# Paddings that move the stationary operands of the projections to other places modulo 512 bytes

## The chip, the cores and the metric

The kernel runs on one core of one Trainium2 chip. The metric is the time of the whole kernel on the device in microseconds, the median of three runs. Matrix products run on TensorE (PE in the profile; its weight loads are shown as PEld), elementwise work on VectorE (DVE), ScalarE (ACT) and GpSimd (POOL), and the loads of weights are issued from SyncE's queue (SP).

## The reference, cut to what matters

Two transformer blocks for a sequence of 256 tokens and a model width of 1024, in float32. The first has a wide input projection, a gated delta rule, a sparse attention, an output projection and a squared-ReLU MLP of width 4096; the second has an input projection, retention, forgetting attention, a cross attention over 256 memories and a gated MLP of width 2816. What this case is about are the projections, products of 256 rows with a weight matrix:

```python
proj = h @ w_in
x = x + merged @ w_out
x = x + jnp.square(jax.nn.relu(h2 @ w_mlp_up)) @ w_mlp_down
...
kv = rmsnorm(mem, g_mem) @ w_xkv
h = h + (jax.nn.silu(hn @ w_gate[l]) * (hn @ w_up[l])) @ w_down[l]
```

## The kernel before, in words

All projections read their weights from HBM in chunks of 512 rows by up to 512 columns (1 MB). A chunk lands in one of four slots of `raw`; ACT rounds it to the 32-bit format float32r (`w_hi`, L1269), DVE (for a few chunks POOL) writes the rest `raw - w_hi` as `w_lo` (L1822), in place of `raw`: both names have the same address. The activations are split in the same way: `s_hi` and `s_lo` hold the transposed rows of the current stage, `hT_hi` and `hT_lo` the 4096 hidden values of the first MLP, `h2_hi` and `h2_lo` the 2816 of the second. Each product in full is the sum of three float32r products: hi by hi, hi by lo, lo by hi.

In `mm` (L476) the weights move and the activations are stationary: each matmul (L496) first loads 128 columns of an activation (512 bytes of each partition) into the array and then streams 512 columns of `w_hi` or `w_lo` (in a few blocks 300, 260 or 256 columns). A pair of two k-tiles by two row tiles gives four matmuls of each of the three kinds, so twelve per pair and 24 per chunk. In the up projection of the first MLP (`up`, L990) the roles are turned round: 128 columns of the weights are stationary, and 256 columns of `s_hi` or `s_lo` move. `mm(B_DN...)` (L1031, L1032) uses `hT_hi`, `hT_lo` as stationary operands, `mm(B_D2...)` (L1244 to L1247) `h2_hi`, `h2_lo`, and all other calls `s_hi`, `s_lo`. Transposes and the small products of the mixers are float32, not float32r.

The order of the work is written out by hand: each engine has its own list, and semaphores tie them. SP's queue waits with a load only until the chunk four places before has been used up (`mm_done`); four chunks are thus in flight.

Tensors are placed one after the other by `sb` (L111), each at the next multiple of 32 bytes. Worked out from their sizes, all in bytes modulo 512 of a partition:

| tensor | lines | place before | distance from the weights |
|---|---|---|---|
| `raw`/`w_lo`, `w_hi` | 161 to 164 | 128 | 0 |
| `s_hi`, `s_lo` | 165, 166 | 128, 128 | 0, 0 |
| `x`, `cst` | 167, 168 | 128, 128 | 0, 0 |
| `mix1`, `mix2` | 193, 200 | 192 | 64 |
| `hT_hi`, `hT_lo` | 196, 197 | 192, 192 | 64, 64 |
| `h2_hi`, `h2_lo` | 204, 205 | 192, 192 | 64, 64 |

`mix1`, the `hT` pair, `mix2` and the `h2` pair lie over each other; they are live at different times. A slot of the weights is 8192 bytes and a row of it 2048, a k-tile of the activations is 1024 bytes and a row tile 512, so every operand of a float32r product begins at the place of its tensor, modulo 512.

Of the kernel before, what the change touches and what calls it, by code (L numbers as in the profile page):

```python
# [5 lines left out]
F32 = mybir.dt.float32  # L6
# [5 lines left out]
P = 128  # L12
# [92 lines left out]
def build(nc, x_in, norm_mix_g, w_in, conv_w, a_log, dt_bias, gdn_norm_g, q_norm_g, k_norm_g, w_out,  # L105
# [4 lines left out]
    with ctx:  # L110
        def sb(name, shape, dt=F32, stack=None):  # L111
            return (stack or ctx).enter_context(nc.sbuf_tensor(name, shape, dt))
# [49 lines left out]
            pass  # L162
        w_lo = sb("w_lo", [P, SLOTS, CK, NCOL], F32R)
        w_hi = sb("w_hi", [P, SLOTS, CK, NCOL], F32R)
        s_hi = sb("s_hi", [P, KT, SEQ], F32R)
        s_lo = sb("s_lo", [P, KT, SEQ], F32R)
        x = sb("x", [P, NT, D])
        cst = sb("cst", [P, C_N])
# [24 lines left out]
        ar = sb("mix1", [P, MIXER], F32, a1)  # L193
        a1.close()
        a2 = ExitStack()
        hT_hi = sb("hT_hi", [P, DFF // P, SEQ], F32R, a2)
        hT_lo = sb("hT_lo", [P, DFF // P, SEQ], F32R, a2)
        hid = sb("hid", [P, 2, 4, SEQ], F32, a2)
        a2.close()
# [2 lines left out]
        a3.close()  # L202
        a4 = ExitStack()
        h2_hi = sb("h2_hi", [P, DFF2 // P, SEQ], F32R, a4)
        h2_lo = sb("h2_lo", [P, DFF2 // P, SEQ], F32R, a4)
        hid2 = sb("hid2", [P, NT, NCOL], F32, a4)
        sg2 = sb("sg2", [P, 2, NT, NCOL], F32, a4)
# [2567 lines left out]
```

How the kernel before makes its waits and increments, by code:

```python
            def load(b, c, i=None):  # L397
                n = blocks[b]["chunk0"] + c
                kn, width = chunk_shape(b, c)
                slot = n % SLOTS
                if n >= SLOTS:
                    sp.wait_ge(sem("mm_done"), at(n - SLOTS + 1, 4, i))
                rows = blocks[b]["w"][CK * P * c:CK * P * c + kn * P]
                src = rows[:, bass.ds(at(blocks[b]["col"], 2 * NCOL, i), width)]
                sp.dma_start(raw[:, slot, 0:kn, 0:width], src.rearrange("(k p) n -> p k n", p=P))\
                    .then_inc(sem(f"loaded{slot}"), 16)
# [1 line left out]
            def base_first():  # L409
                sp.wait_ge(sem("gdn_at"), 2)
                for m in range(NB):
                    cut_base(sp, m, 0)
# [1 line left out]
            def base_second():  # L415
                sp.wait_ge(sem("gdn_at"), 4)
                for m in range(0, NB, 2):
                    cut_base(sp, m, 1)
                sp.wait_ge(sem("base_cut"), 16 * 2 * NB)
                sp.dma_start(BU, base_u.rearrange("m n j i -> (m n) j i")).then_inc(sem("base_cut"), 16)
# [1 line left out]
            def base_return():  # L422
                sp.wait_ge(sem("base_solved"), 1)
                sp.dma_start(base_x[0].rearrange("m n j i -> (m n) j i"), BX).then_inc(sem("base_kept"), 16)
                sp.wait_ge(sem("base_kept"), 16)
                sp.wait_ge(sem("base_zero"), 2)
# [162 lines left out]
            def operands(banks):  # L589
# [1 line left out]
                    if e >= 3:  # L591
                        pe.wait_ge(sem("relu"), 6)
                    if e >= 7:
```

## Time and profile before

| | |
|---|---|
| median of 3 runs | 905.42 us (905.3 to 905.61) |
| span of the profiled execution | 903.6 us |
| PE busy | 892.1 us, 99% |
| PEld busy | 763.9 us, 85% |
| DVE, ACT, POOL busy | 586.7, 447.5, 113.0 us |
| the chain that ended last, on PE | 87% |
| HBM read | 147.59 MB |

The span runs from the first to the last instruction of one profiled execution; the timed runs are 1.8 us longer (905.42 against 903.6), start and end outside the span. A row of matmuls gives a mean duration that is longer than the distance between two starts, since matmuls are pipelined: what counts is the distance, which the timeline and the chain give as a stretch divided by its count.

### The profile page before, as it was taken

How to read it: one execution, taken by the hardware profiler on the slowest of the kernel's cores; microseconds unless marked ns; L12 is line 12 of the kernel's file. 1: busy time of each engine (PE TensorE's matmuls, PEld its weight loads, DVE VectorE, ACT ScalarE, POOL GpSimd, SP SyncE). 2: the span in 40 equal slices, each digit the busy share in tenths (PEclk: the TensorE clock that was granted, in tenths of full speed). 3: DMA queues.
4: the chain of work that ended last, by engine and by line, in shares of the span. 5: the costliest groups of instructions: out<-in, count | busy, mean ns of one | idle time of the engine just before them, and what ended most of it. 6: DMA issues, size and time to landing. Idle time of an engine off the chain costs nothing.

```text
span 903.6 us, 12630 instructions
## 1 busy us (share of the span) xinstructions
PE 892.1 (99%) x5035; PEld 763.9 (85%) x5035; DVE 586.7 (65%) x850; ACT 447.5 (50%) x631; POOL 113.0 (13%) x84
## 2 busy tenths in 40 slices
PE   8999999999999999999999999999999999999998
PEld 6887787888978999988888889888888888889886
DVE  5378978996786566654355747977785565554542
ACT  6265546864535555533345336646554544445430
POOL 0431225655110000000000002100100000000200
PEclk9999999999999999999999999999999999999999
DMA  8874542434235555555558635523542565555562
GB/s 300 202 240 154 172 140 94 130 116 122 87 115 166 186 184 181 183 189 190 190 183 283 203 102 188 177 103 115 168 138 93 177 195 186 186 163 158 187 214 70
DMA packets 83554, 149.74 MB, mean 166 GB/s; under 512 B 8480, under 2 KB 16208, under 8 KB 83376
## 3 DMA queue, kind: packets, MB, share of 16 engines
q1 hardware_dynamic: 80352, 144.55, 49.6%
q10 hardware_dynamic: 2528, 3.63, 1.1%
q0 software_dynamic: 624, 0.87, 0.8%
q8 instruction: 35, 0.57, 0.3%
q14 instruction: 15, 0.12, 0.0%
HBM read 147.59 MB, written 1.44 MB: 165 GB/s over the span
## 4 chain that ended last, share of the span: by engine, by line
PE 87%; DVE 7%; DMA 3%; ACT 1%; issue 1%; POOL 0%; SPq 0%; DVEq 0%; ACTq 0%; POOLq 0%
PE gemm L496 64%; PE mixbank L990 5%; PE gemm L990 5%; DMA raw<-in_w_in_dram 2%; DVE w_lo L1822 2%; PE mixbank L559 1%; PE mixbank L656 1%; PE mixbank L681 1%; DMA x<-in_x_dram 1%; PE mixbank L851 1%; PE mixbank L1162 1%; DVE mix L1943 1%; PE gemm L1190 1%; PE mixbank L667 1%; ACT w_hi L1269 1%
## 5 line engine op out<-in xcount | busy, mean ns | idle before, releaser
L1822 DVE TENSOR_TENSOR w_lo<-raw,w_hi 128x2048 fp32r<-128x2048 f32 (+3 forms) x131 | 284.8, 2182 | 188.3 <-ACT w_hi L1269 188.0
L1269 ACT ACTIVATE w_hi<-raw 128x2048 fp32r<-128x2048 f32 (+3 forms) x140 | 255.2, 1832 | 176.8 <-DMA raw<-in_w_in_dram 52.6
L496 PE MATMUL gemm<-w_hi,s_hi 128*128 128x512 f32 (+3 forms) x784 | 209.0, 386 | 0.9 <-issue 0.6
L496 PE MATMUL gemm<-w_lo,s_hi 128*128 128x512 f32 (+3 forms) x784 | 201.9, 377 | 1.1 <-DVE w_lo L1822 1.1
L496 PE MATMUL gemm<-w_hi,s_lo 128*128 128x512 f32 (+3 forms) x784 | 201.7, 377 | 0.0
L496 PEld LDWEIGHTS gemm<-w_lo,s_hi 128*128 128x128 f32 x784 | 142.6, 188 | 29.1 <-DVE w_lo L1822 1.8
L496 PEld LDWEIGHTS gemm<-w_hi,s_lo 128*128 128x128 f32 x784 | 142.7, 188 | 27.6
L496 PEld LDWEIGHTS gemm<-w_hi,s_hi 128*128 128x128 f32 x784 | 139.5, 188 | 26.8 <-issue 2.2
L2635 POOL TENSOR_TENSOR sm<-sm 128x2 f32<-128x2 f32 (+5 forms) x13 | 22.0, 1696 | 458.7 <-DVE sm L1866 302.8
L2629 POOL TENSOR_TENSOR w_lo<-raw,w_hi 128x2048 fp32r<-128x2048 f32 x9 | 41.3, 4605 | 157.8 <-ACT w_hi L1269 157.8
L1286 ACT ACTIVATE mix<-gemm,sm 128x512 f32<-128x512 f32 (+2 forms) x25 | 16.3, 652 | 53.8 <-PE gemm L496 53.8
L990 PE MATMUL mixbank<-s_hi,w_hi 128*128 128x256 f32 x128 | 36.2, 283 | 0.0
L990 PE MATMUL mixbank<-s_hi,w_lo 128*128 128x256 f32 x128 | 36.2, 283 | 0.0
L990 PE MATMUL mixbank<-s_lo,w_hi 128*128 128x256 f32 x128 | 36.2, 283 | 0.0
L496 PE MATMUL gemm<-w_lo,hT_hi 128*128 128x512 f32 x128 | 35.6, 396 | 0.0
L496 PE MATMUL gemm<-w_hi,hT_hi 128*128 128x512 f32 x128 | 35.5, 396 | 0.0
L496 PE MATMUL gemm<-w_hi,hT_lo 128*128 128x512 f32 x128 | 35.5, 395 | 0.0
L990 PE MATMUL gemm<-s_hi,w_hi 128*128 128x256 f32 x128 | 34.0, 284 | 0.0
L990 PE MATMUL gemm<-s_hi,w_lo 128*128 128x256 f32 x128 | 33.9, 283 | 0.0
L990 PE MATMUL gemm<-s_lo,w_hi 128*128 128x256 f32 x128 | 33.9, 283 | 0.0
L2058 DVE SCALAR_TENSOR_TENSOR mix<-mixbank,cw,mix 128x255 f32<-128x255 f32 (+2 forms) x72 | 29.0, 473 | 3.7 <-ACT mix L1419 3.7
L496 PEld LDWEIGHTS gemm<-w_hi,hT_lo 128*128 128x128 f32 x128 | 24.1, 188 | 5.8
(352 smaller groups left out, 1163.4 us busy)
## 6 DMA issues: line engine op xcount, KB each, us to landing
raw<-in_w_in_dram SPq DMA_DIRECT2D x40, 1024.0 KB, 5.2
raw<-in_w_mlp_up_dram SPq DMA_DIRECT2D x16, 1024.0 KB, 5.7
raw<-in_w_mlp_down_dram SPq DMA_DIRECT2D x16, 1024.0 KB, 5.1
raw<-in_w_gate_dram SPq DMA_DIRECT2D x10, 1024.0 KB, 5.1
raw<-in_w_up_dram SPq DMA_DIRECT2D x10, 1024.0 KB, 5.1
raw<-in_w_down_dram SPq DMA_DIRECT2D x10, 1024.0 KB, 5.1
raw<-in_w_out_dram SPq DMA_DIRECT2D x8, 1024.0 KB, 5.1
raw<-in_w_xkv_dram SPq DMA_DIRECT2D x8, 1024.0 KB, 5.1
```

Source lines behind the costliest of these rows:

```text
L496: return nc.tensor.matmul(G[b % 2][t][:, 0:width], lhs, rhs, start=kt == 0 and not (low_x or low_w), stop=kt == blk["kt"] - 1 and (low_x i ...
L559: last = nc.tensor.transpose(M[q][:, (2 * kk + t) * P:(2 * kk + t + 1) * P], src(2 * q + kk, t), ident)
L656: last = nc.tensor.matmul(M[g % 2][:, j * ns:(j + 1) * ns], qq[:, P * t:P * t + P], kk[:, 0:ns], start=e == 0, stop=e == len(parts) - 1)
L667: last = nc.tensor.transpose(M[2][:, c * P:(c + 1) * P], exps[:, g % 2, c * P:(c + 1) * P], ident)
L681: last = nc.tensor.matmul(outs[k % len(outs)][:, j * width:(j + 1) * width], exps_turned[:, g % 2, (j * per + s) * P:][:, 0:P], values(h, ...
L990: return nc.tensor.matmul(UP_BANKS[b % 2][f][:, 0:SEQ], w, (s_lo if low_x else s_hi)[:, kt, :], start=kt == 0 and not (low_x or low_w), st ...
L1269: nc.scalar.activation(w_hi[:, n % SLOTS, 0:kn, 0:width], raw[:, n % SLOTS, 0:kn, 0:width], ACT.Copy)\
L1286: nc.scalar.activation(dst, G[b % 2][0][:, 0:blocks[b]["n"]], ACT.Copy, scale=scale).then_inc(sem("ev0"), 1)
L1822: V.tensor_tensor(w_lo[:, s, 0:kn, 0:width], raw[:, s, 0:kn, 0:width], w_hi[:, s, 0:kn, 0:width].bitcast(F32), ALU.subtract)\
L2058: ins = V.scalar_tensor_tensor(y, M[CONV_BANK[s]][:, SEQ * j:SEQ * j + SEQ - tap], cw[:, 3 - tap, ct:ct + 1], y, ALU.mult, ALU.add)
L2629: pool.tensor_tensor(w_lo[:, s, 0:kn, 0:width], raw[:, s, 0:kn, 0:width], w_hi[:, s, 0:kn, 0:width].bitcast(F32), ALU.subtract)\
L2635: pool.tensor_tensor(dst, src, MHALF[:, 0:n], ALU.pow).then_inc(sem("root"), 1)
```

## The change

Five tensors that nothing reads or writes are declared between the others, so that everything behind them moves. No instruction is added, removed or put elsewhere.

```diff
         w_hi = sb("w_hi", [P, SLOTS, CK, NCOL], F32R)
+        sb("phase_s_hi", [P, 64])
         s_hi = sb("s_hi", [P, KT, SEQ], F32R)
+        sb("phase_s_lo", [P, 72])
         s_lo = sb("s_lo", [P, KT, SEQ], F32R)
...
+        sb("phase_hT_hi", [P, 72], F32, a2)
         hT_hi = sb("hT_hi", [P, DFF // P, SEQ], F32R, a2)
+        sb("phase_hT_lo", [P, 16], F32, a2)
         hT_lo = sb("hT_lo", [P, DFF // P, SEQ], F32R, a2)
...
         h2_hi = sb("h2_hi", [P, DFF2 // P, SEQ], F32R, a4)
+        sb("phase_h2_lo", [P, 56], F32, a4)
         h2_lo = sb("h2_lo", [P, DFF2 // P, SEQ], F32R, a4)
```

The paddings are 256, 288, 288, 64 and 224 bytes. Distances from the weights modulo 512 after the change, worked out from them: `s_hi` 256, `s_lo` 32, `x` and `cst` 32, `mix1` and `mix2` 96, `hT_hi` 384, `hT_lo` 448, `h2_hi` 96, `h2_lo` 320. The weights stay where they are.

## Rows read from the trace of the kernel before

**Rows 1.** Page, parts 1, 2 and 4: busy time, TensorE's granted clock, chain that ended last.
```profile
PE 892.1 (99%) x5035; PEld 763.9 (85%) x5035; DVE 586.7 (65%) x850; ACT 447.5 (50%) x631; POOL 113.0 (13%) x84
...
PEclk9999999999999999999999999999999999999999
...
PE 87%; DVE 7%; DMA 3%; ACT 1%; issue 1%; POOL 0%; SPq 0%; DVEq 0%; ACTq 0%; POOLq 0%
...
PE gemm L496 64%; PE mixbank L990 5%; PE gemm L990 5%; DMA raw<-in_w_in_dram 2%; DVE w_lo L1822 2%; PE mixbank L559 1%; PE mixbank L656 1%; PE mixbank L681 1%; DMA x<-in_x_dram 1%; PE mixbank L851 1%; PE mixbank L1162 1%; DVE mix L1943 1%; PE gemm L1190 1%; PE mixbank L667 1%; ACT w_hi L1269 1%
```

**Rows 2.** Groups of PE by form: xcount | busy us, mean ns | idle before.
```profile
L496 PE MATMUL gemm<-w_hi,s_lo 128*128 128x512 f32 x688 | 185.8, 390 | 0.0
...
L496 PE MATMUL gemm<-w_hi,hT_lo 128*128 128x512 f32 x128 | 35.5, 395 | 0.0
L990 PE MATMUL gemm<-s_hi,w_hi 128*128 128x256 f32 x128 | 34.0, 284 | 0.0
...
L496 PE MATMUL gemm<-w_hi,h_lo 128*128 128x512 f32 x88 | 24.6, 395 | 0.0
...
L496 PE MATMUL gemm<-w_hi,s_lo 128*128 128x300 f32 x32 | 5.7, 299 | 0.0
...
L496 PE MATMUL gemm<-w_hi,s_lo 128*128 128x256 f32 x32 | 5.1, 283 | 0.0
```

**Rows 3.** The chain that ended last, in order of time: start us, us, what.
```profile
357.11 11.52 PE gemm L990 x96
368.63 11.52 PE mixbank L990 x96
380.15 89.60 PE gemm L496 x384
471.70 43.56 PE gemm L496 x192
...
681.11 3.46 PE mixbank L1162 x16
...
844.24 56.01 PE gemm L496 x240
```

**Rows 4.** Timeline of PE in the first down projection and just behind it.
```profile
391.19 1.09 PE L496 MATMUL gemm<-w_hi,hT_hi 128*128 128x512 f32 x4
392.13 1.09 PE L496 MATMUL gemm<-w_hi,hT_lo 128*128 128x512 f32 x4
...
476.11 1.07 PE L496 MATMUL gemm<-w_hi,s_lo 128*128 128x512 f32 x4
477.02 1.07 PE L496 MATMUL gemm<-w_hi,s_hi 128*128 128x512 f32 x4
```

**Rows 5.** Busy time by stretch: PE, PEld, DVE, ACT, POOL, PEclk, DMA share, GB/s.
```profile
385.00:465.00 80.00, 80.00 (x345) 64.45 (x344) 35.02 (x17) 27.91 (x15) 0.00 (x0) 1.00 0.57 184
475.00:515.00 40.00, 40.00 (x178) 33.14 (x177) 27.22 (x18) 17.67 (x13) 0.70 (x1) 1.00 0.72 243
```

**Rows 6.** Groups of PE by form in 159.95 to 160.20 us.
```profile
L496 PE MATMUL gemm<-w_hi,s_hi 128*128 128x512 f32 x1 | 0.4, 397 | 0.0
L496 PE MATMUL gemm<-w_hi,s_lo 128*128 128x512 f32 x1 | 0.4, 387 | 0.0
```

**Rows 7.** Timeline of PE: a short run of products, and 260-column ones.
```profile
160.00 1.08 PE L496 MATMUL gemm<-w_hi,s_lo 128*128 128x512 f32 x4
160.92 1.08 PE L496 MATMUL gemm<-w_lo,s_hi 128*128 128x512 f32 x4
...
543.62 0.64 PE L496 MATMUL gemm<-w_hi,s_hi 128*128 128x260 f32 x4
544.09 0.64 PE L496 MATMUL gemm<-w_hi,s_lo 128*128 128x260 f32 x4
544.56 0.64 PE L496 MATMUL gemm<-w_lo,s_hi 128*128 128x260 f32 x4
545.04 0.64 PE L496 MATMUL gemm<-w_hi,s_hi 128*128 128x260 f32 x4
```

**Rows 8.** Groups of PE: transposes whose stationary operand lies at 128 and at other places.
```profile
L559 PE MATMUL mixbank<-cst,x 128*128 128x128 f32 x80 | 10.8, 276 | 0.9 <-DMA x<-in_x_dram 0.9
...
L667 PE MATMUL mixbank<-cst,mix 128*128 128x128 f32 x48 | 7.2, 272 | 0.0
```

**Rows 9.** Page, part 6: a load of 1 MB, us to landing.
```profile
raw<-in_w_mlp_down_dram SPq DMA_DIRECT2D x16, 1024.0 KB, 5.1
```

## The prediction

> **What bounds the kernel now.** I read the page first: PE is busy 99% of the span, and the chain that ended last lies on PE for 87%, 64% of it in the products of L496 and 10% in those of L990 [rows 1]. [...] So the time is the number of float32r products times the distance between two of them, and the one thing that this change can touch is that distance. The reader is to see it in two more views. The chain in order of time has long unbroken pieces: 384 products with `hT` take 89.60 us, 233.3 ns each; 240 with `h2` 56.01 us, 233.4 ns; 192 with `s` 43.56 us, 226.9 ns; 96 of the turned form L990 11.52 us, 120.0 ns [rows 3]. The timeline shows the same evenly: four products every 0.94 us in the first, every 0.91 us in the third [rows 4]. [...]
>
> What differs between 227 and 233 ns? The shapes are the same, PE is busy throughout both stretches, and the stretch with the higher DMA share (0.72 against 0.57) and the busier DVE is the faster one [rows 5]. What is left is the place of the stationary operand: at distance 0 from the weights modulo 512 bytes it costs 227, at 64 it costs 233. The next weight load runs beside the current stream (PEld is busy 81% of a stretch in which PE is busy all of it [rows 5]), so both read at the same time. I take it that the two reads disturb each other by an amount that depends on where they lie.
>
> That the disturbance is no fixed number is seen in the short runs. A matmul's duration is its distance to the next plus 162 or 163 ns (390 for 227, 395 for 233 [rows 2, 3]; 283 or 284 for 120). In a run that has just restarted two products side by side take 397 and 387 ns [rows 6], so distances of about 235 and 225 at one and the same place, and 0.92 us for four, 230 each [rows 7]; in long runs it settles at 227. The 260-column products, which end at another place than they begin, come four in 0.47 or 0.48 us, 1.42 us for twelve, 118.3 ns each [rows 7], less than the 120 ns of 256 columns. So the steady pattern at distance 0 is neither the best nor the worst that the pair can do.
>
> **The change part by part.** No instruction, wait or DMA is added or moved. The paddings do four things.
>
> 1. `hT` from 64 to 384 and 448, `h2` from 64 to 96 and 320. 128 x 3 and 88 x 3 products [rows 2], 648, all on the chain (384 + 240 of them are in the two pieces of rows 3). [...] I take 225, the shortest that a row of this form shows (387 - 162 [rows 6]): 8.3 x 648 = 5.4 us saved.
>
> 2. `s` as a stationary operand, `s_hi` to 256, `s_lo` to 32: 688 x 3 = 2064 products of 512 columns and 32 x 3 x 3 = 288 short ones. Not all lie on the path. L496 has 64% of 903.6 = 578 us of the chain; less 151 us for `hT` and `h2` that leaves 427. The products with `s` fill 2064 x 0.227 + 96 x (0.137 + 0.118 + 0.120) = 504 us (the short ones by 299 - 162, by rows 7 and by 283 - 163). So 0.85 of what they gain counts; the rest is cover for the mixers' work on DVE and ACT, which then becomes late by as much. [...] I take 225 again, -2 ns: 3.5 us. The short ones I leave as they are.
>
> 3. `s` as the moving operand in L990, the weights stationary: 768 products, all on the chain. [...] I take the 118.3 ns of the irregular 260-column ones: 1.7 x 768 = 1.3 us.
>
> 4. Everything else moves by 544 bytes. The float32 transposes do not care: with their stationary operand in `x` at 128 they take 276 ns, in `mix` at several places 272 [rows 8], the first with the DMA waits of the start in it. Cost 0, bounds plus and minus 1 us (some 250 transposes by 4 ns). ACT's, DVE's and the DMAs' addresses move too; nothing in the trace tells places apart for them, and PE's cover is wide. Nor does a faster PE meet another bound: a chunk is 24 products, 5.4 us, a load lands in 5.1 us [rows 9], four are in flight, and the stretch at 243 GB/s [rows 5] runs as smoothly as the one at 184.
>
> Sum: 5.4 + 3.5 + 1.3 = 10.2 us, span 903.6 to 893.4; the timed median stands 1.8 us above the span: 895.2 us.
>
> [...]
>
> **The rivals.**
>
> [...]
>
> [...]
>
> [...]
>
> C, no change. The places have nothing to do with it, and 227 against 233 comes of something that the profile doesn't name, such as the order of the accumulation. For it: that the operands can't be told apart by their place alone, since only one other place occurs. Against it: two projections with different tensors, 450 us apart, have the same 233.3 and 233.4. Time 905.4.
>
> **How the numbers follow.** Forecast 0.46, A 0.33, B 0.10, C 0.11. The forecast leads since the mean of the places must be better than 64 for `hT` and `h2` only a little to gain, and those products have four different new places. Its own range is 888 to 902: from twice the gain on `s` and L990 to the gain on half of `hT` and `h2`. The whole range reaches to 877 (part of the way to B, whose chance is small) and to 920 (past A's price); some 0.08 is left out below, 0.12 above. A difference of 0.2%, 1.8 us, is about what a measurement of this kernel can tell from none. Faster by more: 0.46 + 0.10 and a little of C, 0.57; within it 0.10; slower 0.33.
>
> **What would show it.** In the profile after: the mean duration of L496 with `hT` and `h2` down from 395 to about 387 ns, with `s` from 390 to 388, and L990 from 283 to 281 or 282, with the counts as before. The piece of 384 products in the chain is then 86.4 us and the one of 240 54.0 us. [...] The forecast is wrong if any of the new places of `s` costs more than 230 ns, or if DVE or DMA take a visibly larger part of the chain than 7% and 3%.

## The result, and the profile after

| | before | after |
|---|---|---|
| median | 905.85 us (20 runs) | 907.71 us (20 runs, 907.02 to 908.68) |
| ratio | | 1.002, 95% interval 1.0014 to 1.0026 |
| span of the profiled execution | 903.6 us | 906.0 us |

The change makes the kernel slower by 0.2%, where 1.1% faster was forecast. The time lies inside the stated range, on the other side of the old one. The page of the changed kernel has the same counts and nearly the same shares:

```profile
PE 894.6 (99%) x5035; PEld 761.6 (84%) x5035; DVE 587.3 (65%) x850; ACT 447.6 (49%) x631; POOL 113.0 (12%) x84
...
PE 88%; DVE 6%; DMA 3%; ACT 1%; issue 1%; POOL 0%; SPq 0%; DVEq 0%; ACTq 0%; POOLq 0%
```

The chain in order of time (start us, us, what) answers to [rows 3]; line numbers are 5 higher, L995 is the L990 of before and L501 the L496:

```profile
357.19 11.23 PE gemm L995 x96
368.43 11.24 PE mixbank L995 x96
379.67 89.19 PE gemm L501 x384
470.81 44.10 PE gemm L501 x192
...
846.75 55.88 PE gemm L501 x240
```

Per product that is 117.0 ns for L995 (120.0 before), 232.3 for `hT` (233.3), 229.7 for `s` (226.9) and 232.8 for `h2` (233.4). Three of the four kinds became faster. The one that became slower is the one with 2064 products: 2.8 x 2064 x 0.85 = 4.9 us lost; `hT` and `h2` give back 0.5 us and L995, over its eight pieces, 2.2 us. Together +2.2 us; the spans differ by 2.4 us and the medians by 1.9.

The groups by form (xcount | busy us, mean ns | idle before) show which of the `s` products it is:

```profile
L501 PE MATMUL gemm<-w_hi,s_hi 128*128 128x512 f32 x688 | 193.8, 401 | 0.7 <-ACT s_hi L1298 0.3 <-issue 0.3
L501 PE MATMUL gemm<-w_hi,s_lo 128*128 128x512 f32 x688 | 189.0, 394 | 0.0
L501 PE MATMUL gemm<-w_lo,s_hi 128*128 128x512 f32 x688 | 186.9, 391 | 0.8 <-DVE w_lo L1827 0.8
...
L501 PE MATMUL gemm<-w_hi,hT_lo 128*128 128x512 f32 x128 | 35.3, 394 | 0.0
```

The two groups with `s_hi` were before:

```profile
L496 PE MATMUL gemm<-w_hi,s_hi 128*128 128x512 f32 x688 | 192.7, 400 | 0.9 <-issue 0.6 <-ACT s_hi L1293 0.3
L496 PE MATMUL gemm<-w_lo,s_hi 128*128 128x512 f32 x688 | 185.9, 390 | 1.1 <-DVE w_lo L1822 1.1
```

`s_lo`, which now lies 32 bytes from the weights, went from 390 [rows 2] to 394; `s_hi`, at 256, from 390 to 391 and from 400 to 401. (The 400 is a mean that holds the long first products of restarts: the first of the piece of 192 is 316 ns from the next.) The timeline of PE has it too:

```profile
476.18 1.07 PE L501 MATMUL gemm<-w_hi,s_hi 128*128 128x512 f32 x4
477.10 1.08 PE L501 MATMUL gemm<-w_lo,s_hi 128*128 128x512 f32 x4
478.01 1.09 PE L501 MATMUL gemm<-w_hi,s_lo 128*128 128x512 f32 x4
478.94 1.07 PE L501 MATMUL gemm<-w_hi,s_hi 128*128 128x512 f32 x4
```

The four with `s_lo` take 0.93 us from start to start, the first four with `s_hi` behind them 0.91 or 0.92, the next four 0.91. The single starts in the same trace say it more sharply. In the long piece of 192, six distances of twelve are long, in the same order each time, within 1 ns: 235 ns for the last product with `s_hi`, 231, 229, 235 and 232 for the four with `s_lo`, 231 for the next one with `s_hi`; the other six are 226 or 227. The first long one is thus the product during which `s_lo` is first loaded (at 475.02 us such a product starts, and PEld's load of `s_lo` 4 ns behind it). Six times some 5.5 ns over twelve products are the 2.8 ns.

### The profile page after: what moved, and what is told of

The parts are those of the page before. It is cut to its first block, busy times and chain, and to the rows that moved or that the text cites. A ratio compares the mean times of both kernels' runs of the same rounds, so it can differ in the third digit from the quotient of the medians.

```text
span 906.0 us, 12630 instructions
## 1 busy us (share of the span) xinstructions
PE 894.6 (99%) x5035; PEld 761.6 (84%) x5035; DVE 587.3 (65%) x850; ACT 447.6 (49%) x631; POOL 113.0 (12%) x84
## 4 chain that ended last, share of the span: by engine, by line
PE 88%; DVE 6%; DMA 3%; ACT 1%; issue 1%; POOL 0%; SPq 0%; DVEq 0%; ACTq 0%; POOLq 0%
PE gemm L501 65%; PE gemm L995 5%; PE mixbank L995 5%; DMA raw<-in_w_in_dram 2%; DVE w_lo L1827 2%; PE mixbank L564 1%; PE mixbank L661 1%; PE mixbank L686 1%; DMA x<-in_x_dram 1%; PE mixbank L856 1%; PE mixbank L1167 1%; DVE mix L1948 1%; PE mixbank L766 1%; PE gemm L1195 1%; PE mixbank L672 1%
## 5 line engine op out<-in xcount | busy, mean ns | idle before, releaser
L501 PE MATMUL gemm<-w_hi,s_hi 128*128 128x512 f32 (+3 forms) x784 | 210.2, 388 | 0.7 <-ACT s_hi L1298 0.3
L501 PE MATMUL gemm<-w_hi,s_lo 128*128 128x512 f32 (+3 forms) x784 | 205.0, 381 | 0.0
L501 PE MATMUL gemm<-w_lo,s_hi 128*128 128x512 f32 (+3 forms) x784 | 202.9, 379 | 0.8 <-DVE w_lo L1827 0.8
L501 PEld LDWEIGHTS gemm<-w_lo,s_hi 128*128 128x128 f32 x784 | 142.6, 188 | 30.9 <-DVE w_lo L1827 1.5
L501 PEld LDWEIGHTS gemm<-w_hi,s_lo 128*128 128x128 f32 x784 | 142.7, 188 | 29.9
L501 PEld LDWEIGHTS gemm<-w_hi,s_hi 128*128 128x128 f32 x784 | 139.5, 188 | 27.4 <-issue 2.2
L995 PE MATMUL mixbank<-s_lo,w_hi 128*128 128x256 f32 x128 | 35.9, 280 | 0.0
L995 PE MATMUL mixbank<-s_hi,w_lo 128*128 128x256 f32 x128 | 35.7, 279 | 0.0
L995 PE MATMUL mixbank<-s_hi,w_hi 128*128 128x256 f32 x128 | 35.6, 278 | 0.0
L501 PE MATMUL gemm<-w_lo,hT_hi 128*128 128x512 f32 x128 | 35.5, 395 | 0.0
L501 PE MATMUL gemm<-w_hi,hT_lo 128*128 128x512 f32 x128 | 35.3, 394 | 0.0
L501 PE MATMUL gemm<-w_hi,hT_hi 128*128 128x512 f32 x128 | 35.3, 394 | 0.0
L995 PE MATMUL gemm<-s_lo,w_hi 128*128 128x256 f32 x128 | 33.6, 280 | 0.0
L995 PE MATMUL gemm<-s_hi,w_lo 128*128 128x256 f32 x128 | 33.5, 279 | 0.0
L995 PE MATMUL gemm<-s_hi,w_hi 128*128 128x256 f32 x128 | 33.5, 279 | 0.0
L501 PEld LDWEIGHTS gemm<-w_lo,hT_hi 128*128 128x128 f32 x128 | 24.1, 188 | 5.9
```

The lines of the kernel that those rows point to most:

```text
L501: return nc.tensor.matmul(G[b % 2][t][:, 0:width], lhs, rhs, start=kt == 0 and not (low_x or low_w), stop=kt == blk["kt"] - 1 and (low_x i ...
L995: return nc.tensor.matmul(UP_BANKS[b % 2][f][:, 0:SEQ], w, (s_lo if low_x else s_hi)[:, kt, :], start=kt == 0 and not (low_x or low_w), st ...
```

## The experiments

All are the kernel before with its tensors at other places, most by paddings alone, and no kernel leaves out work. A distance is the place of the stationary (or, in L990, moving) operand less that of the weights, modulo 512 bytes. In all of them `x`, `cst` and the mixers' buffers keep their places modulo 512. Line numbers shift by a few with each pad.

### The two halves of the change

```diff
         w_hi = sb("w_hi", [P, SLOTS, CK, NCOL], F32R)
+        sb("pad_s_hi", [P, 64])
         s_hi = sb("s_hi", [P, KT, SEQ], F32R)
+        sb("pad_s_lo", [P, 72])
         s_lo = sb("s_lo", [P, KT, SEQ], F32R)
+        sb("pad_x", [P, 120])
```

> Only s_hi and s_lo move (distances 256 and 32 from the weights), hT, h2, x, cst and the mixers' buffers keep their places modulo 512. Theory G (grid): a stationary operand whose distance from the weights is a multiple of 128 bytes costs 226.7 ns per 512-column product, any other more; s_lo at 32 is off the grid and spoils the pattern of the s products, 229.7 ns on the mean as in the changed kernel; L990 stays at 117.0 ns. So +2.8 ns x 2064 x 0.85 = +4.9 us and -3.0 x 768 = -2.3 us: 2.6 us slower than before, slower than the changed kernel by 0.5 us. Rival U (the loss comes from x, cst and the mixers' buffers, which moved by 544 bytes too): with them back in place the s products stay at 229.7 but the time falls under that of before, -1 to -2 us.

Measured: 908.21 against 905.77 us in the same job, ratio 1.0024 (1.0014 to 1.0034), +2.4 us; the piece of 192 `s` products 44.11 us, L990 11.24 us per 96. As expected by the distance theory; that `x`, `cst` and the mixers' buffers moved in the changed kernel is not needed to explain its loss.

```diff
+        sb("pad_hT_hi", [P, 80], F32, a2)
         hT_hi = sb("hT_hi", [P, DFF // P, SEQ], F32R, a2)
+        sb("pad_hT_lo", [P, 16], F32, a2)
         hT_lo = sb("hT_lo", [P, DFF // P, SEQ], F32R, a2)
...
+        sb("pad_h2_hi", [P, 8], F32, a4)
         h2_hi = sb("h2_hi", [P, DFF2 // P, SEQ], F32R, a4)
+        sb("pad_h2_lo", [P, 56], F32, a4)
         h2_lo = sb("h2_lo", [P, DFF2 // P, SEQ], F32R, a4)
```

> Only hT (384, 448) and h2 (96, 320) move. Theory G: their pieces of the chain are as in the changed kernel, 89.19 us for 384 and 55.9 us for 240 products, so -0.4 and -0.1 us; the whole -0.6 us, within 0.2% of before. Rival U: the same pieces, and no other difference from before. A rival of both, that the s products and the h products disturb each other, would show as a changed distance of the s products from 226.9 ns.

Measured: 905.51 us, ratio 0.9995 (0.9986 to 1.0004); 89.18 and 55.87 us for the two pieces, `s` unchanged at 43.57. The halves add up: +2.4 and -0.3 against +1.9 for both.

### Is it the place, and is it a distance?

`hT` and `h2` were put exactly on the place of the weights:

```diff
+        sb("pad_hT_hi", [P, 112], F32, a2)
         hT_hi = sb("hT_hi", [P, DFF // P, SEQ], F32R, a2)
...
+        sb("pad_h2_hi", [P, 112], F32, a4)
         h2_hi = sb("h2_hi", [P, DFF2 // P, SEQ], F32R, a4)
```

> hT and h2 at distance 0 from the weights, s as before. Theory G: 226.7 ns instead of 233.3 for 648 products, the piece of 384 is 87.1 us and the one of 240 54.4 us, 4.3 us less than before: about 901.5 us. Rival N (the 233 ns belong to the down projections themselves, their order and accumulation, not to the place): 233.3 ns as before, no change.

Measured: 901.54 us, ratio 0.9952 (0.9938 to 0.9965), 4.2 us less. The chain:

```profile
380.06 87.07 PE gemm L498 x384
...
841.49 54.47 PE gemm L498 x240
```

226.7 and 227.0 ns, the numbers of `s`. So nothing in the down projections needs 233 ns; it was the 64 bytes. That answers rival C too.

```diff
+        sb("pad_s_hi", [P, 64])
         s_hi = sb("s_hi", [P, KT, SEQ], F32R)
         s_lo = sb("s_lo", [P, KT, SEQ], F32R)
+        sb("pad_x", [P, 64])
...
+        sb("pad_hT_hi", [P, 48], F32, a2)
...
+        sb("pad_h2_hi", [P, 48], F32, a4)
```

> All six operands at distance 256, hi and lo alike. Theory G: 226.7 ns for s, hT and h2 (-4.3 us from hT and h2, s unchanged). For L990, 117.0 ns if it is the distance 256 that made it faster in the changed kernel (-2.3 us, together 6.6 us less than before, 899 us), 120.0 ns if it was s_lo at 32 (together -4.3 us, 901.5). Rival D (each operand needs a place of its own): hi and lo at one place cost more than in the changed kernel, over 230 ns for s.

Measured: 901.76 us, ratio 0.9952 (0.9938 to 0.9965), and L990 at 11.52 us per 96. The chain:

```profile
380.94 87.07 PE gemm L500 x384
469.97 43.57 PE gemm L500 x192
...
842.37 54.47 PE gemm L500 x240
```

At 256 everything is as at 0, and hi and lo may share a place. For L990 it was not the 256 alone that made the changed kernel faster; it needed `s_lo` at 32. With both at 32 (below) L990 takes 117.8 ns, so 117.0 for the mixture is less than either place gives alone (120.0 and 117.8), and why is open.

```diff
+        sb("pad_w", [P, 16])
         with nc.sbuf_tensor("raw", [P, SLOTS, CK, NCOL], F32) as raw:
...
+        sb("pad_x", [P, 112])
...
+        sb("pad_hT_hi", [P, 16], F32, a2)
```

> Weights and s both 64 bytes further on (s at distance 0, place 192 modulo 512), h2 where it was, now at distance 0, and hT at distance 64, place 256. Theory G, as a distance: s 226.7, h2 226.7 (240 products in 54.5 us), hT 233.3 ns (384 in 89.6 us), the whole 1.7 us less than before. Rival P (what counts is the stationary operand's own place, a multiple of 128 being good): s and h2 233.3, hT 226.7 ns, the whole some 9 us more.

Measured: 904.24 us, ratio 0.9984 (0.9973 to 0.9995).

```profile
380.64 89.60 PE gemm L499 x384
472.19 43.58 PE gemm L499 x192
...
844.68 54.47 PE gemm L499 x240
```

`s` moved with the weights and kept 227.0 ns; `h2` didn't move and fell from 233.4 to 227.0, since the weights came to it; `hT` moved with them and kept 233.3. So it is the distance between the two operands that counts, as far as one move of 64 bytes and the distances 0 and 64 show it.

### Other distances

In the next six, hi and lo lie alike (but for one `h2`), each tensor at a distance of its own, by pads as above. In the last three `s` stays at 0, and the rows that move in L990 have tensors of their own, `u_hi` and `u_lo`, which the next section introduces. Distances that are no multiple of 32 are slices of a longer tensor:

```diff
-        hT_hi = sb("hT_hi", [P, DFF // P, SEQ], F32R, a2)
+        sb("pad_hT_hi", [P, 112], F32, a2)
+        hT_hi_b = sb("hT_hi", [P, DFF // P * SEQ + 8], F32R, a2)
+        hT_hi = hT_hi_b[:, 4:4 + DFF // P * SEQ].rearrange("p (a b) -> p a b", a=DFF // P)
```

> hi and lo alike, distances from the weights: s 64, hT 128, h2 32. Theory G128 (the distance counts modulo 128 bytes): hT 226.7 ns, the piece of 384 is 87.1 us. Rival G256 (it counts modulo 256): hT stays at about 233 ns, 89.5 us. Both: s at 64 costs 233.3 ns, what hT cost there, the piece of 192 is 44.8 us, +11 us on the whole. For h2 at 32 both say more than 226.7 (the changed kernel had 232 and 235 ns at 32 with s_lo). L990 with s at 64: under 120 ns if any place off the grid breaks its pattern.

> hi and lo alike: s 32, hT 96, h2 192. Theory G128: h2 at 192 equals 64, 233.3 ns; s at 32 more than 226.7, near the 231 to 235 ns of s_lo in the changed kernel, then +7 to +14 us on the whole; hT at 96 unknown, 228 to 235. Rival G256: h2 at 192 may differ from 64. Rival D (hi and lo need different places; it was the change between the two that spoiled the pattern, not the 32): s at 32 alone locks at 226.7 or below.

> hi and lo alike: s 96, hT 160, h2 224. Theory G128: s equals what hT shows at 96 in the kernel with s at 32, hT equals what s shows at 32 there, h2 at 224 equals s at 96. Rival G256 or larger: these pairs differ. L990 at 96 shows whether its time depends on the distance or only on being off the grid.

> s at 0, hT at 16, h2 at 240, u at 192 bytes from the weights. What is open is how narrow the good place 0 is. Theory narrow (any shift of 16 bytes or more breaks it): hT 384 products in 89 us or more, h2 240 in 55 us or more. Rival wide (32 bytes is where it breaks, within them nothing changes): 87.1 and 54.5 us. u at 192: as a moving operand no worse than 120 ns.

> s at 0, hT at 8, h2 at 248, u at 48. Theory narrow: both broken, 89 and 55 us or more. Rival wide or in lines of 16 bytes: 8 bytes stay in the same line as 0 for hT (87.1 us), and 248 is in the line before (as 240). u at 48: between 32 (117.8 ns) and 64 (113.3 ns).

> s at 0, hT at 208, h2_hi at 0 and h2_lo at 192, u at 80. hT at 208: near 192 (229.0 ns, 87.9 us for 384) if the good region around 0 reaches down to 192. h2 with hi at 0 and lo at 192, both good places: under 229 ns if places may differ, over it if a change of the distance between hi and lo kicks the pattern by itself. u at 80: 113 to 120 ns, between 64 and 96.

| hi and lo alike (`s`; `hT`; `h2`; L990's `u`, else `s`) | median | ratio | interval |
|---|---|---|---|
| 64; 128; 32 | 911.13 us | 1.0066 | 1.0041 to 1.0091 |
| 32; 96; 192 | 911.85 | 1.0070 | 1.0047 to 1.0093 |
| 96; 160; 224 | 916.22 | 1.0116 | 1.0086 to 1.0145 |
| 0; 16; 240; u 192 | 900.62 | 0.9942 | 0.9922 to 0.9962 |
| 0; 8; 248; u 48 | 903.55 | 0.9974 | 0.9964 to 0.9984 |
| 0; 208; 0 and 192; u 80 | 904.31 | 0.9984 | 0.9973 to 0.9994 |

The two times of the kernel with 0, 16, 240 and `u` 192 were 902.45 and 898.78 us; more on this below. From the chains of the first three of them, in that order:

```profile
366.31 10.88 PE mixbank L994 x96
377.19 89.60 PE gemm L500 x384
468.75 44.80 PE gemm L500 x192
...
848.48 56.01 PE gemm L500 x240
```

```profile
380.10 89.96 PE gemm L500 x384
472.01 44.79 PE gemm L500 x192
...
851.66 54.97 PE gemm L500 x240
```

```profile
382.17 89.60 PE gemm L500 x384
473.72 44.98 PE gemm L500 x192
...
854.70 56.01 PE gemm L500 x240
```

and of the kernels with 16 and 240, and with 8 and 248:

```profile
378.79 89.59 PE gemm L508 x384
...
842.82 54.44 PE gemm L508 x240
```

```profile
379.88 88.58 PE gemm L510 x384
...
842.96 56.01 PE gemm L510 x240
```

Each piece divided by its count, with those of the kernels above, gives a table for the stationary operand of a 512-column product:

| distance, hi and lo | ns | distance, hi and lo | ns |
|---|---|---|---|
| 0, 256 | 226.7 to 227.0 | 192 | 229.0 |
| 8 | 230.7 | 208 | 231.8 (89.03 / 384) |
| 16, 32, 64, 128, 160, 224 | 233.3 or 233.4 | 240 | 226.8 |
| 96 | 234.3 | 248 | 233.4 |

0, 64 and 256 were measured on all three tensors, 32, 96 and 240 on two, with equal results within 0.3 ns; the others on one.

With hi and lo at different distances: 256 and 32 229.7, 0 and 192 229.1 (54.99 / 240), 384 and 448 232.3, 96 and 320 232.8. What was thrown out: that a period of 128 bytes is enough (128 costs 233.3), that 0 is the middle of a wide good region (8 and 16 are bad), and that what counts is the line of 16 bytes in which the operand begins (8 begins in the line of 0, 248 in that of 240, and both are bad). What stands: 0, 256 and 240 are good, and no other distance tried comes within 2 ns of them.

The single starts show that in the long pieces each distance with hi and lo alike has a pattern that repeats, exactly or nearly: 227, 227, 226 at 0 and 240, reached after four to eight products; 231 and 236 in turn at 64; 231, 232, 238 at 160; 229, 229, 234, 230, 231 at 8. What the runs show is that the distance sets the time. That the two reads meet somewhere, as the prediction took it, fits this but is not shown: no run takes one of the reads away.

### The version that the findings point to

For the moving operand of L990 the same kernels gave, per product (a piece of 96 divided by 96): 0 and 256 120.0 ns, 32 117.8, 64 113.3 (10.88 us), 96 120.0; the three with `u`, whose tensors are introduced below, 192 117.8, 48 118.3 and 80 120.0. As a stationary operand `s` has 226.9 ns at 0 and 233.3 at 64, as a moving one 120.0 and 113.3. So the up projection got tensors of its own, and `hT` and `h2` got the pads of 112 floats that put them at 0:

```diff
         hT_lo = sb("hT_lo", [P, DFF // P, SEQ], F32R, a2)
+        sb("pad_u_hi", [P, 16], F32, a2)
+        u_hi = sb("u_hi", [P, KT, SEQ], F32R, a2)
+        u_lo = sb("u_lo", [P, KT, SEQ], F32R, a2)
...
-                    ... w, (s_lo if low_x else s_hi)[:, kt, :],
+                    ... w, (u_lo if low_x else u_hi)[:, kt, :],
...
             def turn_hi(norm=None, banks=range(4)):
+                s_hi = u_hi if norm == NORMS["mlp"] else stat_hi
...
```

> s, hT and h2 at distance 0 as stationary operands. The rows of the first MLP's up projection get tensors of their own, u_hi and u_lo, 64 bytes from the weights, in the room behind hT. Theory G256 with the table so far (as a moving operand 64 is best, as a stationary one 0): L496 226.7 ns throughout, L990 113.3 ns (10.88 us per 96), so 4.3 + 5.1 = 9.4 us less than before, about 896.4 us. Rival: the two wishes can't be had together, since the pattern of one stage depends on the rest; then L990 or the s products miss these numbers.

Measured: 900.16 against 905.80 us, ratio 0.9939 (0.9925 to 0.9952). The 4.3 us of `hT` and `h2` came in full, of L990's 5.1 us only a third:

```profile
333.65 11.31 PE gemm L996 x96
344.96 11.31 PE mixbank L996 x96
...
378.88 87.07 PE gemm L502 x384
```

11.31 us are 117.8 ns, though `u` has the same 64 bytes that gave 113.3 with `s`. Two more kernels asked why: one moved `u` on by 512 bytes (`sb("pad_u_2k", [P, 128], F32, a2)`), one made it a view of the `s` buffers 64 bytes on (`s_lo` and `u_lo` likewise):

```diff
-        s_hi = sb("s_hi", [P, KT, SEQ], F32R)
+        s_hi_b = sb("s_hi", [P, KT * SEQ + 128], F32R)
+        s_hi, u_hi = (s_hi_b[:, n:n + KT * SEQ].rearrange("p (a b) -> p a b", a=KT) for n in (0, 16))
```

> As the kernel with u_hi and u_lo behind hT (s, hT, h2 at 0, u at 64 modulo 512, where L990 took 117.8 ns and not the 113.3 that s had at 64), u moved on by 512 bytes, so that its distance is 64 modulo 2048 too, as that of s was. Theory K (the moving operand's distance counts modulo 1024 or 2048): 113.3 ns, 10.88 us per 96, and the whole 3.4 us less than with u before, 896.7 us. Rival H (what counts is that u lies high in the partition, behind byte 131072, and s low): 117.8 ns as before, 900.2 us.

> u_hi and u_lo are the buffers of s_hi and s_lo seen 64 bytes further on, so at the place where s had 113.3 ns in L990; as stationary operands s, hT and h2 are at 0. Theories K and H both: L990 113.3 ns (10.88 us per 96), L496 226.7 ns, the whole 9.4 us less than before, 896.4 us. Rival E (the 113.3 ns came from something else in that kernel, such as where hT or h2 lay or the pattern at entry): 117.8 ns again, 900 us.

Measured: 900.25 us, ratio 0.9937 (0.9922 to 0.9953), and 899.85 us, ratio 0.9934 (0.9921 to 0.9948); in both 11.31 us per 96. Neither a longer period nor `u`'s place high in the partition explains it by itself; the two together were not tried, since the view has `u_lo` 512 bytes further on than `s_lo` lay. What does show is in the single times. The kernel with `s` at 64 had 909.70, 912.87, 909.63 and 912.55 us, and the one profiled was the first, with 113.3 ns. 4.5 ns x 768 is 3.5 us; its two levels are 2.9 to 3.2 us apart. The kernel with `u` at 192 (and 16, 240) had 902.45 and 898.78 us, 3.7 us apart, and the one profiled was the slower, with 117.8 ns. So two more kernels, the view with 192 bytes (and `hT`, `h2` at 240), and with 192 alone:

> The same with 192 bytes instead of 64 for u, and hT and h2 at 240. hT at 240 as h2 there before: 226.7 ns, 87.1 us for 384. L990: theory K says no more than that 192 is another place, 113 to 120 ns. Theory H: in the low half the time may differ from the 117.8 ns that u had at 192 in the high half; equal times at 192 in both halves speak against H.

> u at 192 as the shifted view of the s buffers; s, hT and h2 at 0. Theory B (two steady patterns: at 64 and at 192 a run of L990 falls at its start into one of 113.3 or into one of 117.8 ns and stays there, by chance of the moment, not by the place): the single times of this one program fall into two groups 3.5 us apart (4.5 ns x 768), some near 896.4 and some near 899.9 us, with nothing between. Rival E (something fixed in the earlier kernel decided): all single times lie within a microsecond, near 899.9.

Measured: 897.82 us, ratio 0.9913 (0.9895 to 0.9931), from the two times 899.37 and 896.27; and 899.86 us, ratio 0.9932 (0.9918 to 0.9945), from 900.18, 899.75, 899.86, 897.45 and 900.65. L990 took 11.31 us per 96 in both profiled executions, the slower ones. One time of five lies 2.3 us under its nearest neighbour, the other four within 0.9. Neither forecast for this kernel was met: the times are not all within a microsecond, and the low one is 1 us above the 896.4 of the two groups. So three kernels, perhaps four, have two levels. That they are two steady patterns of L990 is inferred: 113.3 ns was caught in one profile and 117.8 in others, but never both in one kernel. Nor is it chance alone: of the kernels with 64 bytes, the one with `s` had two low times of four, the three with `u` none of fourteen (899.24 to 900.75 us). What chooses is open. `hT` at 240 had 87.07 us, as at 0.

> The same with 128 bytes for u. If the moving operand's pattern has a period of 64 bytes of its own, 128 equals 64 and 192: 117.8 or 113.3 ns. If 0, 128 and 256 are alike (period 128): 120.0 ns, the whole 901.5 us.

Measured: 900.48 us, ratio 0.9944 (0.9929 to 0.9959), L990 11.39 us per 96, 118.6 ns: neither forecast was right, 128 is a place of its own. The lowest ratio, 0.9913, is that of the view with 192 bytes and `hT`, `h2` at 240, from two times 3.1 us apart. Of the versions with five times the views with 64 and 192 bytes are the fastest, 0.66 and 0.68% under the kernel before. Two pads alone, `hT` and `h2` at 0, gave 0.48%; the intervals overlap, and what speaks for the rest is L990's 11.31 us in place of 11.52, eight times.

## Why the prediction was wrong

**Step 1** of the change, `hT` and `h2` to 225 ns, 5.4 us saved: this step failed. They went to 232.3 and 232.8 ns, 0.5 us. The 225 came from the shortest single product in a run that had not settled [rows 6], taken as a mean. Such a short one is paid for by its neighbours, as the 397 ns beside it in the same rows shows, and away from 0, 240 and 256 the mean over a piece was 229.0 to 234.3 ns. The lowest mean of all distances is 226.7, and the kernel before already had it for `s` (226.9). The sentence that the steady pattern at distance 0 is neither the best nor the worst that the pair can do was true of single products and false of the mean, which is what is paid.

**Step 2**, `s` to 225 ns, 3.5 us saved: failed by the same mistake, with the sign turned. `s_hi` at 256 is as good as at 0 (43.57 us in the kernel with all at 256), `s_lo` at 32 is not, and the mixture costs 229.7 ns, 4.9 us. The factor 0.85 for the part on the chain fits here: 2.8 x 2064 x 0.85 - 2.2 gives 2.7 us, and the run with `s` alone was 2.4 us slower. It did not hold for larger losses: with `s` at 64, 32 and 96 the spans grew by 4.3, 6.4 and 10.5 us, which with the parts of `hT`, `h2` and L990 taken out is about 0.7 of 6.4 or 7.4 ns x 2064.

**Step 3**, L990 to 118.3 ns, 1.3 us saved: right in direction, larger in size, 117.0 ns and 2.2 us. The direction was luck. The 118.3 came from the first of two blocks of 260 columns; in the second, in the same trace and at the same places, the products come every 120.0 ns (3.84 us for 32):

```profile
549.19 0.64 PE L496 MATMUL gemm<-w_hi,s_hi 128*128 128x260 f32 x4
...
553.03 0.64 PE L496 MATMUL gemm<-w_lo,s_hi 128*128 128x260 f32 x4
```

So 260 columns are no evidence for places that are better than 0; and `s` at 256 alone left L990 at 120.0 ns.

**Step 4**, everything else at 0: right, by the two halves.

**Rival A**, at 0.33, held that 0 is a special place and that leaving it takes `s` to the 233.3 ns of `hT` and `h2`, 918 us for the whole. It was right that 0 is special and that leaving it costs, at most places, what `hT` and `h2` paid or a little less or more. Its picture of one pattern at 0 and another at every other place is not borne out: 64 has a steady pattern too, only a slower one (231 and 236 ns in turn), and 240 and 256 have the 226 and 227 ns of 0. Its price of 6.4 ns for all of `s` was too high, since 256 is as special as 0 and only `s_lo` left it. Its point of decision, 5.4 / (2064 x 0.85) = 3.1 ns lost per product of `s`, assumed the 5.4 us from step 1; with 0.5 us from there and 2.2 from L990, 1.5 ns decide, and 2.8 were lost.

**Rivals B and C** are out. B, at 0.10, took 216 ns for a float32r product of 512 columns and came to 864.4 us, and the low end of the whole range, 877, leans on it. No run shows such a product: the 216 ns are the distance of L1162's float32 products of 256 columns (3.46 us for 16 [rows 3]), the fastest piece with 512 columns has 226.7 ns, and the lowest single time of any kernel here is 896.27 us. Against C, that places are worth nothing, the distance in bytes moves a float32r product of 512 columns by up to 7.6 ns (234.3 - 226.7), and it is worth 4.2 us for `hT` and `h2` alone.

So the reading that found the cause (227 against 233 ns at two distances) was right, and the rows for its direction were at hand: of the two distances with long pieces, the better was 0, and the change took `s_lo` away from it and put neither `hT` nor `h2` on it. I set the mean of unseen places better than both seen ones, on the strength of single products.

## What to carry to other kernels

If PE is busy all the time, divide long pieces of the chain by their counts and compare kinds of the same shape: 227 against 233 ns was visible before anything was changed. An extreme of single instructions is no mean; take the price of an unseen setting from means over whole pieces, and let the better of the settings seen be the default. Once a cause is suspected, put the slow one exactly where the fast one is (here two pads of 112 floats, 0.5%) before trying new places.

## What the runs showed of the hardware

A float32r product of 512 columns takes 226.7 to 227.0 ns if its stationary operand lies 0, 240 or 256 bytes from the moving one (modulo 512 bytes), and 229.0 to 234.3 ns at the eleven other distances tried with hi and lo alike; the distance counts and not the place, as far as one move shows it (weights and `s` moved together by 64 bytes: 43.58 us for 192 products, 43.56 before). Each of these distances has a pattern that repeats, exactly or nearly, 226 and 227 ns at the good ones, 231 and 236 ns at 64. With 256 columns moving and the weights stationary, 0 and 256 are among the slowest (120.0 ns); 64 gave 113.3 ns, the fastest that was seen, in one profile with `s`, and 117.8 ns in three with `u`. The time of one and the same program has two levels, 2.9 to 3.7 us apart, in three of these kernels. The float32 transposes of [rows 8] kept their 272 and 276 ns in the changed kernel.
